# Routing gates scattered by adding indirect DMAs into a zeroed DRAM table, in place of one-hot matmuls (single core)

## The chip, the core and the metric

The kernel runs on one core of one Trainium2 chip. The metric is the device time of one execution in microseconds. The median of three runs of the kernel before is 1440.53 us (1440.34 to 1441.02).

## The reference, cut to what matters

A residual block over 512 frames of width 1024: RMSNorm, one input projection, pool mixers and attention with a forget gate, an output projection, then a retrieval over 16,384 single-neuron experts (PEER). All of it is float32. The part that the change touches is the retrieval:

```python
q = (ht @ w_query).reshape(T, PEER_HEADS, 2, PEER_QUERY // 2)        # 8 heads, 2 x 128
s1 = einsum('thc,kc->thk', q[:, :, 0], sub_keys[0])                   # 128 keys
s2 = einsum('thc,kc->thk', q[:, :, 1], sub_keys[1])
v1, i1 = top_k(s1, 16);  v2, i2 = top_k(s2, 16)
cand_s = v1[..., :, None] + v2[..., None, :]                          # 256 candidates
top_s, top_pos = top_k(cand_s, 16)                                    # 16 experts per head
expert_idx = i1 * 128 + i2 at top_pos
gates = softmax(top_s)
a = gelu(einsum('thkd,td->thk', expert_u[idx], x))
y = einsum('thk,thkd->td', gates * a, expert_v[idx])
```

So each frame uses 8 x 16 = 128 experts with a gate each. Two heads of one frame may pick the same expert, and then their gates add up.

## The kernel before

Weights stream in chunks of 128 x 1024 float32 (512 KB), numbered `n` over the whole kernel. SyncE (the SP queue) loads chunk `n` into a raw slot (3 slots; in the last stage 7). ScalarE rounds it to its high part (`hi_to`, L514), another engine subtracts to get the low part (L484 on GpSimd; in the last stage every fourth on VectorE, L1439), and TensorE multiplies in three passes (L748 to L750): high by high, high by low, low by high. Four pairs of high and low parts exist (`SPLIT`), so a split can be at most four chunks ahead of TensorE. `w_lo` counts the low parts and `w_used` the chunks that TensorE has finished; the raw slot comes free with the low part.

Stages in TensorE's order:

1. Mixers: projections, attention, pool mixers, output projection, norm (0 to some 180 us).
2. Query: 16 chunks of `w_query`, and the scores against the keys (to 306 us). `save_scores` moves the scores to SBUF.
3. Up: the product of all 16,384 rows of `expert_u` with frames 128 to 511 (`DT` = 384 frames), 4 chunks early and 124 in this stage (`up`). ScalarE applies the gelu (L683) and stores the result to the DRAM tensor `a_dram`.
4. Down: 32 quads of four chunks of `expert_v`. The weights of a quad are gates times `a_dram`: `load_quad` brings both from DRAM, VectorE multiplies (`product`, L1452), ScalarE and VectorE split (L728, L1458), TensorE accumulates in six PSUM banks.

Frames 0 to 127 take another way: GpSimd gathers the 128 picked rows of `expert_u` by indirect DMAs (L494; 128 rows of 4 KB for each, one per frame) into 8 buffers, VectorE takes a dot product of each with the frame (`dot`, L1300), and in the down stage 128 rows of `expert_v` are gathered in the same way and added (`add_row`, L1432).

VectorE does the top-k (`retrieve`), in 8 units of one block of 128 frames and 4 heads. Here all 8 units run first, with dots between from the fifth on; one softmax follows, and then the dense gate table of frames 128 to 511 is built. For each group of 4 frames VectorE makes one-hot rows of the two key indices (L1408), multiplies one by the gates (L1415), and TensorE multiplies the two (L1004), which gives the 128 x 128 gates of a frame in PSUM. ScalarE copies them to SBUF (L709), and four of the six parts of 64 frames go to DRAM (L718). These 96 groups lie inside 48 of the up chunks, two to a chunk.

GpSimd's instructions stand in one list by chunk number; `picks_after(n)` says which gathers follow chunk `n`. Every engine runs its list in order, so an instruction that waits holds back all that stand behind it.

Of the kernel before, what the change touches and what calls it, by code (L numbers as in the profile page):

```python
# [47 lines left out]
GROUP = 4  # L48
GROUPS = DT // GROUP
HALF = 64  # L50
HALVES = DT // HALF
KEPT = 2
SENT = HALVES - KEPT
HALF_GROUPS = HALF // GROUP
# [3 lines left out]
VRAW = 7  # L58


UPS_RETR, UPS_SOFT, UPS_GATE = 64, 6, 48
UP_SOFT = UP_EARLY + UPS_RETR
UP_GATE = UP_SOFT + UPS_SOFT
UP_REST = UP_GATE + UPS_GATE
CHUNK_GROUPS = GROUPS // UPS_GATE
DOTS_ROUND = 8
DOTS_RETR = 32
DOTS_WAIT, DOTS_SOFT = 5, 11
DOTS_GATE = DOTS_RETR + DOTS_SOFT
SPLITS_ON_POOL = True  # L70
PIECES = 8
# [4 lines left out]
C_ID, C_MASK, C_IOTA, C_BLOCK, C_ONES, C_CNT = 0, 128, 256, 384, 512, 640  # L76
N_CONST = 704
# [5 lines left out]
def program(nc, xvT, wst, consts, w_pool, keysT, uT, u, v, out):  # L83
    g_dram = nc.dram_tensor("gates_dram", (SENT, P, NCH, HALF), F32, kind="Internal").ap()
    a_dram = nc.dram_tensor("a_dram", (NCH // 2, P, 2, DT), F32, kind="Internal").ap()
    f_dram = nc.dram_tensor("forget_dram", (HEADS, T), F32, kind="Internal").ap()
    v_rows = v.rearrange("c p n -> (c p) n")
    xT = xvT[:, N_VEC:].rearrange("p (k t) -> p k t", t=T)
    ctx = ExitStack()
    with ctx:  # L90
# [11 lines left out]

        edge = ExitStack()
# [9 lines left out]
        dense.close()  # L113


        late = ExitStack()
        xraw = sb("xraw", [P, VRAW - RAW, D], F32, late, "right")
        gt = [sb(f"gt{i}", [P, SENT, QUAD * HALF], F32, late, "right") for i in (1, 2)]
        wf = [sb(f"wf{i}", [P, QUAD, DT], F32, late, "right") for i in (1, 2)]
        Wh = [sb("Wh1", [P, QUAD, DT], F32R, late, "right")]  # L120
        Wl = [sb("Wl1", [P, QUAD, DT], F32R, late, "right")]

# [29 lines left out]
        mixers.close()  # L152


        ups = ExitStack()
        gbuf = sb("gbuf", [P, 2, NCH, HALF], where=ups)
        act_a = sb("act_a", [P, 2, 2, DT], where=ups)
        picked = sb("picked", [P, ROWS, D], where=ups)
        picks = sb("picks", [P, PICKS], U32, ups)
        pick_a = sb("pick_a", [P, PICKS], where=ups)  # L160
        gates = ExitStack()
        oh = sb("oh", [P, 2, 2, GROUP, P], where=gates)
        sel = sb("sel", [P, 3, TB, PH, TOPK], where=gates)
        slotT = sb("slotT", [P, 2, DT], where=gates)
        junk = sb("junk", [P, D], BF16, gates)
        gates.close()
        gt.insert(0, sb("gt0", [P, SENT, QUAD * HALF], where=ups))
        wf.insert(0, sb("wf0", [P, QUAD, DT], where=ups))
        Wh.insert(0, sb("Wh0", [P, QUAD, DT], F32R, ups))
        Wl.insert(0, sb("Wl0", [P, QUAD, DT], F32R, ups))  # L170
        ups.close()
# [18 lines left out]
        gr = sb("gr", [P, TB, PH], where=retr)  # L190
        retr.close()


        y = gbuf[:, 0, :, :].rearrange("p c t -> p (c t)")
# [5 lines left out]
        GP = 2  # L200
        SS, PV = 2, 3
        S_BANK, PT_BANK = 4, 6
        GATE_BANK, IOTA_BANK = 4, 5
# [15 lines left out]
        w_hi, w_lo, w_used, pool_split = sem("w_hi"), sem("w_lo"), sem("w_used"), sem("pool_split")  # L219
        blockr_ready, sq_hi, sq_lo = sem("blockr_ready"), sem("sq_hi"), sem("sq_lo")  # L220
# [18 lines left out]
        tr_ready, tr_saved = sem("tr_ready"), sem("tr_saved")  # L239
        oh_ready, oh_used, gp_used = sem("oh_ready"), sem("oh_used"), sem("gp_used")  # L240
        gp_stored = [sem("gp_stored0"), sem("gp_stored1")]
# [13 lines left out]


        FREE_BANKS = 2
# [85 lines left out]
        def lows(n):  # L343

            q, c = divmod(n - V_W, QUAD)
            return n + 1 if n < V_W else q + 1 if by_dve(n) else V_W + (QUAD - 1) * q + c + 1
# [11 lines left out]
        def picks_after(n):  # L358

            retr = [j for j in range(DOTS_RETR) if n == UP_W + 16 + j * 4 // 3]  # L360
            soft = [DOTS_RETR + i for i in range(DOTS_SOFT) if n == UP_W + UP_SOFT - 5 - UP_EARLY + i]
            gates = [DOTS_GATE + i for i in range(PICKS - DOTS_GATE)
                     if n == UP_W + UP_GATE - 1 - UP_EARLY + 7 * i // 12]
            downs = [PICKS + i for i in range(PICKS) if n == (V_W + i - 2 if i >= ROWS else V_W - 2 + i // 2)]
            return retr + soft + gates + downs
# [9 lines left out]
        def _(sp):  # L375
# [9 lines left out]

            def load_quad(q):
# [10 lines left out]
                sp.dma_start(gt[s][:, :, :], g_dram[:, :, chunks, :].rearrange("h p c t -> p h (c t)"))\  # L397
                  .then_inc(gt_in[s], 16)
# [15 lines left out]
            for n in range(1, END_W):  # L414
                if n == 4:
                    sp.dma_start(wp[:, :, :], w_pool).then_inc(in_pool, 16)
                    sp.dma_start(keys[:, :, :], keysT).then_inc(in_keys, 16)
# [1130 lines left out]
```

## Time and profile before

| | |
|---|---|
| median of three runs | 1440.53 us |
| the profiled execution's own time | 1441.41 us |
| its span, first to last instruction | 1439.4 us |
| TensorE busy | 1431.6 us (99%), granted clock 1.00 throughout |
| VectorE busy | 1133.4 us (79%) |
| GpSimd busy | 979.8 us (68%) |
| ScalarE busy | 574.4 us (40%) |
| DMA | 381.57 MB, mean 265 GB/s |

The profile gives busy time by engine and by group of instructions, what each engine waited for, and the chain of work that ended last. The span is shorter than the execution's own time by 2.0 us, which lies around the first and last instruction. "PE" is TensorE's matmuls, "PEld" its weight loads, "DVE" VectorE, "ACT" ScalarE, "POOL" GpSimd, and "SPq" the queue of SyncE.

### The profile page before, as it was taken

The page shows a single profiled execution, that of the slowest core. Times are in us where ns is not written, and L with a number is a line of the kernel's source. Part 1 is how long each engine was busy: PE and PEld are TensorE (multiplying, and loading weights), DVE is VectorE, ACT ScalarE, POOL GpSimd, SP SyncE. Part 2 cuts the span into 40 slices and gives each one's busy share as a digit, 9 for nine tenths or more (in the row PEclk, how much of TensorE's full clock was granted, in tenths as well). Part 3 has the DMA queues.
Part 4 walks back from the last instruction along what each step waited for, and adds up shares of the span by engine and source line. Part 5 has one row for each costly group of instructions (what it writes and reads, how often), then busy time and mean ns, then how long its engine had stood idle before and what let it go on. Part 6 is the DMA issues. An engine that isn't in the chain of part 4 may idle for free.

```text
span 1439.4 us, 20447 instructions
## 1 busy us (share of the span) xinstructions
PE 1431.6 (99%) x7551; PEld 1277.2 (89%) x7551; DVE 1133.4 (79%) x1876; ACT 574.4 (40%) x799; POOL 979.8 (68%) x533
## 2 busy tenths in 40 slices
PE   9999999999999999999999999999999999999998
PEld 7766798899999999999999999888888888888887
DVE  6678551769999999699999995498777777777775
ACT  5775453333333333444444444333333333333332
POOL 3421544346888788866766675599887888878883
PEclk9999999999999999999999999999999999999999
DMA  6221332235778888989999986998888888888883
GB/s 227 103 89 45 103 113 100 89 100 184 251 262 268 273 272 273 348 281 364 355 360 355 372 296 230 371 383 340 346 346 346 327 326 345 344 341 328 331 302 117
DMA packets 122293, 381.57 MB, mean 265 GB/s; under 512 B 11768, under 2 KB 28280, under 8 KB 122240
## 3 DMA queue, kind: packets, MB, share of 16 engines
q1 hardware_dynamic: 70384, 202.69, 39.5%
q0 software_dynamic: 36864, 134.23, 25.3%
q10 hardware_dynamic: 14992, 44.06, 7.8%
q8 instruction: 18, 0.29, 0.1%
q14 instruction: 35, 0.29, 0.1%
HBM read 336.89 MB, written 44.06 MB: 265 GB/s over the span
## 4 chain that ended last, share of the span: by engine, by line
PE 95%; DVE 2%; DMA 1%; ACT 1%; issue 0%; SPq 0%; DVEq 0%
PE bank L748 28%; PE bank L749 28%; PE bank L750 28%; PE bank L1004 6%; PE bank L936 1%; DMA wf<-a_dram 1%; PE bank L884 1%; PE bank L907 0%; PE wide L896 0%; DVE pad L1235 0%; PE bank L815 0%; PE wide L815 0%; PE bank L826 0%; PE bank L822 0%; PE wide L822 0%
## 5 line engine op out<-in xcount | busy, mean ns | idle before, releaser
L484 POOL TENSOR_TENSOR wl<-raw,wh 128x1024 fp32r<-128x1024 f32 x208 | 507.7, 2442 | 277.7 <-ACT wh L514 275.1
L748 PE MATMUL bank<-hh,wh 128*128 128x384 f32 (+1 forms) x1184 | 416.2, 352 | 0.2 <-DVE hl L1251 0.2
L749 PE MATMUL bank<-hl,wh 128*128 128x384 f32 (+1 forms) x1184 | 406.4, 343 | 0.0
L750 PE MATMUL bank<-hh,wl 128*128 128x384 f32 (+1 forms) x1184 | 406.4, 343 | 0.0
L748 PE MATMUL bank<-wh,Wh 128*128 128x512 f32 x768 | 299.0, 389 | 0.7 <-DVE Wl L1458 0.7
L750 PE MATMUL bank<-wh,Wl 128*128 128x512 f32 x768 | 298.8, 389 | 0.0
L749 PE MATMUL bank<-wl,Wh 128*128 128x512 f32 x768 | 298.8, 389 | 0.0
L514 ACT ACTIVATE wh<-raw 128x1024 fp32r<-128x1024 f32 (+1 forms) x217 | 227.8, 1050 | 141.4 <-PE bank L750 136.4
L748 PEld LDWEIGHTS bank<-hh,wh 128*128 128x128 f32 x1184 | 222.8, 188 | 7.9 <-DVE hl L1251 0.6
L749 PEld LDWEIGHTS bank<-hl,wh 128*128 128x128 f32 x1184 | 222.8, 188 | 7.1 <-issue 0.2
L750 PEld LDWEIGHTS bank<-hh,wl 128*128 128x128 f32 x1184 | 222.3, 188 | 7.6
L494 POOL DMA_INDIRECT picked<-v_dram,picks x128 | 200.5, 1567 | 24.9 <-issue 21.7
L748 PEld LDWEIGHTS bank<-wh,Wh 128*128 128x128 f32 x768 | 144.1, 188 | 30.9 <-issue 1.2
L750 PEld LDWEIGHTS bank<-wh,Wl 128*128 128x128 f32 x768 | 144.1, 188 | 30.1
L749 PEld LDWEIGHTS bank<-wl,Wh 128*128 128x128 f32 x768 | 144.1, 188 | 29.8
L1300 DVE SCALAR_TENSOR_TENSOR junk<-picked,wide 128x1024 bf16<-128x1024 f32 x128 | 155.1, 1212 | 12.3 <-DMA picked<-u_dram,picks 10.1
L1432 DVE SCALAR_TENSOR_TENSOR wide<-picked,pick_a,wide 128x1024 f32<-128x1024 f32 x128 | 163.8, 1280 | 0.5
L484 POOL TENSOR_TENSOR wl<-xraw,wh 128x1024 fp32r<-128x1024 f32 x54 | 131.1, 2428 | 43.5 <-ACT wh L514 42.9
L514 ACT ACTIVATE wh<-xraw 128x1024 fp32r<-128x1024 f32 x72 | 76.4, 1061 | 199.1 <-PE bank L750 181.9
L683 ACT ACTIVATE act_a<-bank 128x384 f32<-128x384 f32 x124 | 61.0, 492 | 224.8 <-PE bank L750 210.9
L494 POOL DMA_INDIRECT picked<-u_dram,picks x128 | 130.1, 1016 | 29.3 <-issue 14.1
L1408 DVE TENSOR_TENSOR oh<-bank,slotT 128x1024 f32<-128x1024 f32 x96 | 117.5, 1224 | 12.1 <-PE bank L1004 8.6
(200 smaller groups left out, 1628.6 us busy)
## 6 DMA issues: line engine op xcount, KB each, us to landing
raw<-uT_dram SPq DMA_DIRECT2D x128, 512.0 KB
xraw<-v_dram SPq DMA_DIRECT2D x72, 512.0 KB, 8.5
raw<-v_dram SPq DMA_DIRECT2D x56, 512.0 KB, 9.1
a_dram<-act_a ACTq DMA_DIRECT2D x64, 384.0 KB
wf<-a_dram SPq DMA_DIRECT2D x32, 768.0 KB, 6.8
raw<-wst_dram SPq DMA_DIRECT2D x40, 512.0 KB
gates_dram<-gbuf ACTq DMA_DIRECT2D x32, 512.0 KB
gt<-gates_dram SPq DMA_DIRECT2D x32, 512.0 KB, 4.0
```

The source lines that it names most:

```text
L484: pool.tensor_tensor(wl[:, n % SPLIT, :], raw_of(n), wh[:, n % SPLIT, :].bitcast(F32), ALU.subtract).then_inc(w_lo, 1)
L494: pool.indirect_dma_start(out=picked[:, j % ROWS, :], out_offset=None, in_=u if j < PICKS else v_rows, in_offset=bass.IndirectOffsetOnAxis ...
L514: act.activation(wh[:, n % SPLIT, part], raw_of(n)[:, part], ACT.Copy).then_inc(w_hi, 1)
L683: act.activation(a_of(j), bank[n % 2][:, 0:DT], ACT.Gelu).then_inc(out_done, 1)
L748: pe.matmul(dst, ah, bh, start=start, stop=False)
L749: pe.matmul(dst, ah, bl, start=False, stop=False)
L750: return pe.matmul(dst, al, bh, start=False, stop=stop)
L884: last = pe.matmul(bank[S_BANK + o][:, at:at + (b + 1) * P], qn[rows, c, b * P:(b + 1) * P], kn[rows, c, 0:(b + 1) * P], start=True, stop= ...
L1004: last = pe.matmul(bank[GP + of % 2][:, t * P:(t + 1) * P], oh[:, of % 2, 1, t, :], oh[:, of % 2, 0, t, :], start=True, stop=True)
L1300: dve.scalar_tensor_tensor(junk[:, :], picked[:, j % ROWS, :], 1.0, wide[:, :], ALU.mult, ALU.mult, accum_out=pick_a[:, j:j + 1]).then_inc ...
L1408: step(dve.tensor_tensor(oh[:, s], bank[IOTA_BANK][:, 0:P].unsqueeze(1).unsqueeze(1).broadcast_to(both), slotT[:, 0:2, at].unsqueeze(3).br ...
L1432: dve.scalar_tensor_tensor(wide[:, :], picked[:, j % ROWS, :], pick_a[:, i:i + 1], wide[:, :], ALU.mult, ALU.add).then_inc(first_added, 1)
```

## The change

- The gate table `g_dram` is now a full table of 128 x 128 x 384 floats (25.2 MB) in DRAM. SP zeroes it with 32 DMAs (`clear`), two ahead of each of the weight loads 5 to 20; the source is a zeroed tile of 256 floats, which later holds the keys, so the load of the keys moves from chunk 4 to chunk 24 and waits for all clears.
- The one-hots, the matmuls of L1004 with their nine transposes, ScalarE's copies and the stores of the gates go away. In their place VectorE computes the table position of each gate (`spots`, in `center`), and GpSimd issues 384 indirect DMAs (`scatter`), each of which adds one float for each of 128 frames to the table. They go 16 at a time, one head of one block; before the next head of the block GpSimd waits until all earlier ones of that block have landed.
- The softmax is done by unit, right behind its retrieval (`center`, `exponentials`, `normalize`); the order of the units is new (`UNITS`).
- GpSimd splits no up chunk any more. VectorE does all 124 low parts (`split_up`), one for each 2,700 elements of its other work (`work`, `spend`), and the rest behind the retrieval.
- No dot stands inside the retrieval. Behind it stand four splits with three dots, the last softmax, and then the remaining splits with 117 dots spread over them; eight dots stand among the first two products of the down stage.
- GpSimd's order in the up stage: scatters of six units (`SENDERS`), with 8 row gathers behind the third head of (2, 1) and 3 behind each head of (3, 1); then the other 108 row gathers (`send_gates`).
- `load_quad(0)` stands four chunks before the down stage on SP's queue and waits for all scatters. In the down stage the first rows start later and go at nine rows to eight chunks; the gelu of the dots and the product with the gates come behind quad 1.

```diff
+            def clear(i):
+                size = NCH // CLEARS
+                sp.dma_start(g_dram[:, size * i:size * (i + 1), :]...,
+                             blank.unsqueeze(1).broadcast_to([P, size * DT // BLANK, BLANK])).then_inc(cleared, 16)
...
                 if q == 0:
-                    sp.wait_ge(oh_used, GROUPS)
-                    sp.wait_ge(pick_ready, 1)
-                    for half in range(2):
-                        sp.wait_ge(gp_stored[half], 16 * PIECES * (SENT // 2))
+                    sp.wait_ge(sel_ready, len(SOFT))
+                    for b in range(DB):
+                        sp.wait_ge(scattered[b], 16 * PICKS)
...
+            def scatter(b, h):
+                for k in range(TOPK * h, TOPK * h + TOPK):
+                    pool.indirect_dma_start(out=g_flat, out_offset=bass.IndirectOffsetOnAxis(
+                                                ap=spots[:, b - 1, k:k + 1], axis=0),
+                                            in_=sel[:, 2, b, h, k % TOPK:k % TOPK + 1], in_offset=None,
+                                            compute_op=ALU.add).then_inc(scattered[b - 1], 16)
+            def send_gates():
+                rows = 0
+                pool.wait_ge(cleared, 16 * CLEARS)
+                for i, (b, hg) in enumerate(SENDERS):
+                    pool.wait_ge(spots_ready, i + 1)
+                    pool.wait_ge(sel_ready, SOFT.index((b, hg)) + 1)
+                    for h in range(4 * hg, 4 * hg + 4):
+                        if h:
+                            pool.wait_ge(scattered[b - 1], 16 * TOPK * h)
+                        scatter(b, h)
+                        for j in range(rows, rows + ROWS_BESIDE[i][h % 4]):
+                            row(j)
+                        rows += ROWS_BESIDE[i][h % 4]
+                for j in range(rows, PICKS):
+                    row(j)
...
+            def split_up():
+                n, splits = UP_W + splits, splits + 1
+                dve.wait_ge(w_hi, made_hi(n))
+                dve.tensor_tensor(wl[:, n % SPLIT, :], raw_of(n), wh[:, n % SPLIT, :].bitcast(F32), ALU.subtract)\
+                   .then_inc(u_lo, 1)
+            def spend(elements):
+                if owed is not None:
+                    owed += elements + HEAD
+                    if owed >= SHARE:
+                        owed -= SHARE
+                        split_up()
...
+            for u in UNITS:
+                n = DOTS_UNIT if u[0] > 1 else 0
+                if u == UNITS[1]:
+                    owed = -24000
+                retrieve(*u, tuple(range(dots, dots + n)), before)
+                before = None
+                if u in SOFT:
+                    center(u)
+                    before = u
+            for i in range(4):
+                split_up()
+                if i < 3:
+                    dot(dots + i)
+            dots += 3
+            normalize(before)
+            ups_left, dots_left = NCH - UP_EARLY - splits, PICKS - DOTS_LATE - dots
+            for i in range(ups_left):
+                split_up()
+                for j in range(dots + i * dots_left // ups_left, dots + (i + 1) * dots_left // ups_left):
+                    dot(j)
```

The constants are `UNITS = ((1, 0), (0, 0), (1, 1), (0, 1), (2, 0), (2, 1), (3, 0), (3, 1))`, `ROWS_BESIDE = ((0, 0, 0, 0), (0, 0, 0, 0), (0, 0, 0, 0), (0, 0, 8, 0), (0, 0, 0, 0), (3, 3, 3, 3))`, `SHARE, HEAD = 2700, 150`, `DOTS_LATE = 8`, `DOTS_UNIT = 0`.

## Rows read from the trace of the kernel before

**Rows 1.** The page: the span, busy time by engine, granted clock in slices.

```profile
span 1439.4 us, 20447 instructions
...
PE 1431.6 (99%) x7551; PEld 1277.2 (89%) x7551; DVE 1133.4 (79%) x1876; ACT 574.4 (40%) x799; POOL 979.8 (68%) x533
...
PEclk9999999999999999999999999999999999999999
```

**Rows 2.** The page: the chain that ended last, by line.

```profile
PE bank L748 28%; PE bank L749 28%; PE bank L750 28%; PE bank L1004 6%; PE bank L936 1%; DMA wf<-a_dram 1%; PE bank L884 1%; PE bank L907 0%; PE wide L896 0%; DVE pad L1235 0%; PE bank L815 0%; PE wide L815 0%; PE bank L826 0%; PE bank L822 0%; PE wide L822 0%
```

**Rows 3.** The chain in order of time: start, duration, what (first groups of gates).

```profile
599.61 0.89 PE bank L1004 x8
602.58 0.89 PE bank L1004 x8
```

**Rows 4.** Groups of instructions by line and form: busy us, mean ns, idle before.

```profile
L1300 DVE SCALAR_TENSOR_TENSOR junk<-picked,wide 128x1024 bf16<-128x1024 f32 x128 | 155.1, 1212 | 12.3 <-DMA picked<-u_dram,picks 10.1
L1408 DVE TENSOR_TENSOR oh<-bank,slotT 128x1024 f32<-128x1024 f32 x96 | 117.5, 1224 | 12.1 <-PE bank L1004 8.6 <-ACT bank L700 2.4
L1415 DVE TENSOR_TENSOR oh<-oh,bank 128x512 f32<-128x512 f32 x96 | 65.6, 683 | 0.4
```

**Rows 5.** Timeline of ScalarE: gelu of up chunks, first and last.

```profile
310.59 0.49 ACT L683 ACTIVATE act_a<-bank 128x384 f32<-128x384 f32 x1 [3.56 <-PE bank L750]
314.69 0.49 ACT L683 ACTIVATE act_a<-bank 128x384 f32<-128x384 f32 x1 [2.66 <-PE bank L750]
318.91 0.49 ACT L683 ACTIVATE act_a<-bank 128x384 f32<-128x384 f32 x1 [2.78 <-PE bank L750]
...
909.01 0.49 ACT L683 ACTIVATE act_a<-bank 128x384 f32<-128x384 f32 x1 [1.29 <-PE bank L750]
```

**Rows 6.** Timeline of VectorE: ends of the first two units of the retrieval.

```profile
286.30 2.35 DVE L1364 TENSOR_REDUCE sel<-hit 128x64 f32<-128x1024 f32 x2
...
333.40 2.35 DVE L1364 TENSOR_REDUCE sel<-hit 128x64 f32<-128x1024 f32 x2
```

**Rows 7.** One line's instructions, whole span: VectorE's low parts, ns min/median/max.

```profile
L1439 DVE TENSOR_TENSOR wl<-raw,wh x14: 1226/1226/2958, 933.7 to 1420.6; 128x1024 fp32r<-128x1024 f32 x14
```

**Rows 8.** One line's instructions: GpSimd's indirect DMAs, ns min/median/max.

```profile
L494 POOL DMA_INDIRECT picked<-u_dram,picks x128: 937/960/1895, 364.6 to 870.3; - x128
L494 POOL DMA_INDIRECT picked<-v_dram,picks x128: 941/1704/2427, 892.3 to 1415.9; - x128
```

**Rows 9.** Timeline of GpSimd: two gathers back to back.

```profile
892.33 0.96 POOL L494 DMA_INDIRECT picked<-v_dram,picks  x1
893.59 0.94 POOL L494 DMA_INDIRECT picked<-v_dram,picks  x1 [0.30 <-issue]
```

**Rows 10.** Stretches, instructions of L494 alone: POOL busy us (x count), clock, DMA share, GB/s.

```profile
340.00:567.00 227.00, 43.88 (x38) 1.00 0.78 259
599.00:880.00 281.00, 75.24 (x79) 1.00 0.92 336
```

**Rows 11.** Stretches, all engines: busy us (x count) each, clock, DMA share, GB/s.

```profile
12.00:58.00 46.00, 46.00 (x204) 36.39 (x203) 29.67 (x43) 29.02 (x44) 19.69 (x10) 1.00 0.41 147
...
700.00:820.00 120.00, 120.00 (x810) 120.00 (x809) 114.26 (x153) 53.80 (x82) 81.40 (x55) 1.00 0.98 362
...
909.00:1437.00 528.00, 526.02 (x2336) 435.48 (x2334) 400.40 (x258) 177.65 (x160) 420.14 (x215) 1.00 0.84 326
```

**Rows 12.** DMA issues: what, queue, count, size, us to landing; and GpSimd's queue: packets, MB, share.

```profile
q0 software_dynamic: 36864, 134.23, 25.3%
...
nf<-forget_dram ACTq DMA_DIRECT2D x8, 256.0 KB, 4.2
...
out_dram<-gbuf SPq DMA_DIRECT2D x2, 256.0 KB, 2.6
```

More of the change, by code:

```diff
@@ L101, in program @@
         identr = sb("identr", [P, P], F32R)
+        blank = keys[:, :, :].rearrange("p a k -> p (a k)")
         edge = ExitStack()
@@ L356, in landed, with rows_after, adds_to @@
             return (raw_in[n % RAW], 16 * (n // RAW + 1)) if n < V_W else (v_in[c % VRAW], 16 * (c // VRAW + 1))
[L358 to L365, printed above, removed]
+        def rows_after(c):
+            return [i for i in range(ROWS, PICKS) if c == ROWS + (i - ROWS) * 8 // 9]
+        def adds_to(q):
+            return min(PICKS, 9 * q // 2 - 3)
         def row_in_x(k):
@@ L450, in _, with row @@
         def _(pool):
-            for n in range(END_W):
+            def row(j):
+                if j == 0:
+                    pool.wait_ge(picks_ready, 1)
+                if j >= PICKS + ROWS:
+                    pool.wait_ge(first_added, j - PICKS - ROWS + 1)
+                elif j >= ROWS:
+                    pool.wait_ge(dots_done, j - ROWS + 1)
+                k = j % PICKS
+                pool.indirect_dma_start(out=picked[:, j % ROWS, :], out_offset=None, in_=u if j < PICKS else v_rows,
+                                        in_offset=bass.IndirectOffsetOnAxis(ap=picks[:, k:k + 1], axis=0))\
+                    .then_inc(row_in[j % ROWS], 16)
+            def scatter(b, h):
[19 more added lines that the diff above has]
+                    row(j)
+            for n in [n for n in range(END_W) if not UP_W <= n < V_W]:
+                if n == V_W:
+                    send_gates()
                 if n == 0:
@@ L1290, in _, with work @@
                        .then_inc(att_lo, 1)
+            splits, owed = 0, None
+            def split_up():
+                nonlocal splits
+                n, splits = UP_W + splits, splits + 1
[3 more added lines that the diff above has]
+            def spend(elements):
+                nonlocal owed
+                if owed is not None:
[3 more added lines that the diff above has]
+                        split_up()
+            def work(elements, instruction):
+                step(instruction)
+                spend(elements)
             def dot(j):
@@ new lines, in normalize @@
+            def normalize(u):
+                b, hg = u
+                heads = slice(0, PH) if b == 0 else slice(4 * hg, 4 * hg + 4)
+                n = heads.stop - heads.start
+                assert splits >= EXP_UPS.get(u, 0)
+                dve.wait_ge(ge_ready, SOFT.index(u) + 1)
+                work(n * TOPK, dve.tensor_reduce(gs[:, b, heads], ge[:, b, heads, :], AX.X, ALU.add))
+                fence()
+                work(n, dve.reciprocal(gr[:, b, heads], gs[:, b, heads]))
+                fence()
+                dve.tensor_tensor(sel[:, 2, b, heads, :], ge[:, b, heads, :],
+                                  gr[:, b, heads].unsqueeze(2).broadcast_to([P, n, TOPK]), ALU.mult)\
+                   .then_inc(sel_ready, 1)
@@ L1305, in retrieve @@
+            def retrieve(b, hg, dots, before):
                 heads = slice(4 * hg, 4 * hg + 4)
@@ L1498, in _constants @@
     c[:, C_ONES:C_ONES + P] = 1.0
+    for b in range(DB):
+        c[:, C_TOK + b] = P * b + p
     for g, w in enumerate(WINDOWS):
```

433 lines of the change are left out of this document (184 added, 249 removed).

## Prediction

> **What bounds the kernel now.** I read the page first: TensorE is busy for 1431.6 of 1439.4 us at a granted clock of 1.00 in every slice, while VectorE has 306 us to spare and GpSimd 460 [rows 1]. The chain that ended last says the same: it lies on TensorE's matmuls nearly from end to end, and 6% of it is L1004, the gate matmuls [rows 2]. So time can be taken away only from TensorE's own list, as long as nobody makes it wait. In order of time the chain shows the gates as pieces of 0.89 us, one for each of the 96 groups [rows 3, 4]. ScalarE's gelus give the pace of an up chunk without gates: (318.91 - 310.59) / 2 = 4.16 us; the last one stands at 909.0 [rows 5]. Then I looked at what would take over the work. The groups of L494 say what an indirect DMA costs GpSimd, and the stretches say how full the DMA engines are: 0.98 of their time and 362 GB/s between 700 and 820 us, where weights, rows and gates move together [rows 8 to 11].
>
> **What is removed.** 96 x 0.89 = 85.4 us of matmuls and 1.0 us of transposes (nine of 0.11 us, the same length as one of the eight pieces of a group) leave TensorE's list: 86 us. The floor, if nobody waits, is 1439.4 - 86 = 1353 us, with the up stage over at 909 - 86 = 823. VectorE loses 117.5 + 65.6 = 183 us of one-hots [rows 4].
>
> **VectorE.** It gains 124 low parts of 1.23 us [rows 7], 152 us, less than it loses, and its units become shorter, since GpSimd's subtractions no longer run beside them. By the code's rule (one split for 2,700 elements; a unit has some 29,000) there are 66 splits at the end of the eighth unit and 70 after the four behind it; 54 are left with 117 dots, 2.17 to a split. A unit without GpSimd beside it takes about 27 us (the first one's 5 us of top-k for each of two groups, and 17 for the rest), with 11 splits 41 us, with the small softmax about 44. TensorE takes 46 us for 11 chunks. Both keep pace, so I cost this at nothing in the middle. At the beginning it isn't nothing: the first split stands at the end of the second unit, at about 317 us, where TensorE wants it at 306; but what sets the end is GpSimd, below, so these 11 us are covered.
>
> **The clears.** 25.2 MB go out beside the early loads. Between 12 and 58 us the core moves 147 GB/s at a share of 0.41 [rows 11]. Ten of the sixteen pairs fall there: 15.7 MB, 342 GB/s more, 489 in all against the 362 that the fullest stretch carries. That leaves 5.8 MB, 16 us of backlog. A load is asked for some three chunks before it is needed, which is about as much. The cost is 0 to 16 us; I take 5.
>
> **The scatters, the term that decides.** The trace has no scatter. The nearest row is the gather: also one instruction for 128 frames with an index each. It takes 0.94 to 0.96 us wherever nothing is in its way, and two back to back stand 1.26 us apart [rows 8, 9]. In the retrieval the mean is 43.88 / 38 = 1.15 us, in the gate stage 75.24 / 79 = 0.95 [rows 10]. A scatter moves 4 bytes instead of 4 KB for each index. If the issue costs what the bytes cost, it may be far below 0.9 us; if it goes by the index, it is the same; an add may cost more. Bounds: below 0 (an issue that is hidden wholly), by the nearest rows 0.94; above, 1.90, the longest gather of `expert_u`. I take 1.26, since the row's flat 0.94 to 0.96 over gathers in busy and idle DMA looks like a price by index. The slower mean in the retrieval (some 190 scatters, +0.2 each, 38 us) and the wait instruction that stands between two gathers and not between two scatters (up to 0.3 each) go in opposite directions, and I take neither.
>
> Before a head GpSimd waits for all earlier ones of the block. 21 heads have such a wait; in four of them row gathers lie over it, 17 are bare. A small store lands 2.6 us after its issue, a busy one 4.2 [rows 12]; I take 2.6: 44 us. The Trainium skill (DMA: Bandwidth & Descriptors, Anatomy of one DMA) gives a fixed cost of about 2.0 us to a GpSimd DMA, most of it the receipt from the target memory; by that this term would be 34 us and the time 10 us less.
>
> The first scatter can start when unit (1, 0) is done (the first unit of before ends at 288.6 [rows 6]), plus `center`, the first half of the next unit and the softmax: 288.6 + 13.4 = 302, with the clears' 5 us 307. Later units come every 46 us, and 64 scatters with four waits take 64 x 1.26 + 4 x 2.6 = 91. So GpSimd falls behind from its second unit on and waits for nobody: 307 + 384 x 1.26 (484) + 44 + 20 row gathers at 1.26 (25) = 860 us for the last scatter.
>
> **Who waits for it.** VectorE does splits and dots in one list, and the dots need rows that GpSimd issues behind the scatters. Row 0 comes at about 640 us instead of the 600 at which VectorE wants it; row 8 only after four heads of (3, 1), near 780. The 20 rows beside the scatters carry VectorE to split 78. There it stands until 860, and TensorE with it, with 46 of 124 chunks to go, where before it would be well into them. That is the wait which takes the place of the gate matmuls.
>
> Behind it the DMA engines are the limit: 100 rows (52.4 MB), 42 chunks of weights (22.0) and 46 halves of a 384 KB store (9.0) are 83.4 MB, at 362 GB/s [rows 11] 230 us. TensorE's 46 x 4.16 = 191, VectorE's 100 x 1.30 + 46 x 1.2 = 185 and GpSimd's 100 x 1.26 = 126 lie under it. The up stage ends at 860 + 230 + 4 = 1094 instead of 909.
>
> The rest of the span stays: 1439.4 - 909.0 = 530 us. In the down stage a quad must now move 6.03 MB (gates and `a_dram` 1.57, weights 2.10, 4.5 rows 2.36) in 16.4 us, 368 GB/s against 326 now; by the ceiling of 362 that is 0.3 us a quad, 8 us at most, of which I take none.
>
> **Sum.** 1094 + 530 = 1624, about 185 us more than the profiled 1439.4. The execution's own time is 2 us above its span and 0.9 above the median of the runs, so I say 1625.
>
> In general the time is 765 + the end of the scatters. It equals the time before at 675, which is a scatter of (675 - 307 - 69) / 384 = 0.78 us.
>
> **Rivals.**
> - *Cheap scatters.* If an issue goes by its bytes and costs 0.5 us, GpSimd keeps up with the units; the last softmax is ready at about 610, the last scatter done at 660, and the time 1425. Even a scatter for nothing leaves 610 + 18, and 1393, because the rows stay behind the scatters and the DMA ceiling takes 230 us. For it speaks that the bytes are a thousandth; against it, that the gather never falls below 0.937 us [rows 8]. It decides from 0.78 us down.
> - *An add has more descriptors.* A read of the table, a read of the source and a write are three where a gather has two. With 1.5 x 0.96 + 0.3 = 1.74 us a scatter the last one ends at 1044, and the time is 1809. The Trainium skill (Collectives: The Full Stack, The bandwidth ceiling: the fold count and why AG ≠ RS ≠ AR) says that an add in the DMA has two source reads with a descriptor each where a copy has one; no row here shows an add.
> - *The DMA engines are slower than the issue.* 128 single floats are 8 for each engine. On GpSimd's queue a packet takes 0.253 x 1439.4 x 16 / 36,864 = 0.158 us [rows 12], and 8 of them just 1.26 us. From there on the landing counts and not the issue; with two such turns for each float a scatter takes 2.5 us and the time is about 2110. Against it: those packets have 4 KB.
> - *TensorE's clock.* While TensorE stands still in the long wait, the clock may fall to the lower level, and at half speed a chunk takes 8.3 us. If it stayed there, 46 chunks would take 382 us instead of 230, and the time would be 1777. In the trace the clock never falls, since TensorE never rests.
>
> **How the numbers follow.** Forecast (issue by index, 1500 to 1750): 0.50. Three descriptors: 0.20. Slow DMA engines: 0.10. Clock: 0.05. Cheap scatters: 0.13. A case between, within 0.2% (about what a measurement of this kernel can tell from no change): 0.02. With 0.94 us a scatter and no gap the sum is 1502, with 1.90 it is 1870; the range goes from 1400, which takes in nearly all of the cheap scatters, to 1900, and leaves out the slow DMA engines and the edges of the others, in all some 0.17. Faster 0.13, same 0.02, slower 0.85.
>
> **What would show it.** In the profile after: the group of the scatters with 384 instructions and its mean (0.78 us is the turning point); GpSimd busy without a gap from 307 us to the last scatter; VectorE's dots waiting for the DMA of the rows, and TensorE's matmuls of L748 for VectorE's low parts, with 40 to 60 us lost before 660 and more up to the last scatter; a DMA share near 0.98 in the stretch behind it; no L1004. I am wrong if the scatters' mean lies under 0.8 us, if the clears hold up the mixers by more than 16 us, or if the wait before a head is many times 2.6 us.

## The result, and the profile after

The changed kernel takes 1982.45 us (median of 4 runs, 1977.43 to 1987.2) beside 1440.57 us for the kernel before: a ratio of 1.376, 95% interval [1.372, 1.380]. It is slower, as forecast, but by 542 us and not by 185; the time lies outside the range of 1400 to 1900.

The page of the changed kernel: span, TensorE, VectorE and GpSimd in 40 slices, the granted clock, DMA share, GpSimd's DMA queue, and the chain by line.

```profile
span 1985.2 us, 18841 instructions
...
PE 1384.2 (70%) x6774; PEld 1208.6 (61%) x6774; DVE 1009.6 (51%) x1819; ACT 535.6 (27%) x720; POOL 1307.4 (66%) x793
...
PE   9999997999992000023000224999889999999999
...
DVE  5775359988880000011000114888778666666662
...
POOL 3424435766667777677676777656579888888862
PEclk9999998999996555557555667999989999999999
DMA  9942323766663111143111436999999999999981
...
q0 software_dynamic: 92160, 134.46, 25.5%
...
POOL gates_dram L470 30%; PE bank L770 11%; PE bank L772 11%; PE bank L771 11%; DMA picked<-u_dram,picks 9%; DMA gates_dram<-sel,spots 3%; DVE junk L1308 2%; DMA raw<-v_dram 1%; POOL picked L463 1%; DMA raw<-wst_dram 1%; DMA nf<-forget_dram 1%; ACT pr L640 0%; PE bank L906 0%; PE bank L958 0%; ACT wh L551 0%
```

Against [rows 1] TensorE all but stands still from the 13th to the 24th slice (0 to 3 tenths), and VectorE with it. Only GpSimd works through it, and the DMA engines are at 0.1 to 0.4. The matmuls of the gates are gone (6774 instead of 7551 matmuls), and no L1004 is left; the chain, which in [rows 2] lay on TensorE nearly from end to end, now has 30% of the span in the scatters' instructions (L470). The same in the waits (engine, line, what it waited for: us in total, times, longest):

```profile
DVE junk L1308 <- DMA picked<-u_dram,picks: 610.4, 54, 281.8
...
PE bank L770 <- DVE wl L1284: 571.0, 12, 273.2
...
POOL gates_dram L470 <- issue: 211.7, 366, 4.8
...
POOL gates_dram L470 <- DMA gates_dram<-sel,spots: 40.0, 17, 4.1
```

TensorE (L770 to L772 are L748 to L750 of before) waits 571 us for VectorE's low parts in only 12 waits, the longest 273 us; VectorE stands at its dots (L1308) for rows that GpSimd has not yet asked for. The scatters, by their line (count, ns min/median/max, first and last start):

```profile
L470 POOL DMA_INDIRECT gates_dram<-sel,spots x384: 1539/1548/2659, 312.6 to 1206.7; - x192
```

A scatter is 1.55 us of GpSimd, never less than 1.539. The gathers of `expert_u` (L463) stayed at 936/944 ns (minimum and median), beside 937/960 in [rows 8]. And a stretch of GpSimd's timeline in which nothing else runs (start, duration, what, idle time before it and what ended that):

```profile
700.92 1.55 POOL L470 DMA_INDIRECT gates_dram<-sel,spots  x1 [1.71 <-DMA gates_dram<-sel,spots]
702.77 1.54 POOL L470 DMA_INDIRECT gates_dram<-sel,spots  x1 [0.30 <-issue]
704.62 1.55 POOL L470 DMA_INDIRECT gates_dram<-sel,spots  x1 [0.30 <-issue]
708.07 1.54 POOL L470 DMA_INDIRECT gates_dram<-sel,spots  x1 [1.90 <-issue]
709.91 1.55 POOL L470 DMA_INDIRECT gates_dram<-sel,spots  x1 [0.30 <-issue]
711.77 1.56 POOL L470 DMA_INDIRECT gates_dram<-sel,spots  x1 [0.30 <-issue]
713.64 1.56 POOL L470 DMA_INDIRECT gates_dram<-sel,spots  x1 [0.31 <-issue]
715.50 1.54 POOL L470 DMA_INDIRECT gates_dram<-sel,spots  x1 [0.30 <-issue]
717.35 1.55 POOL L470 DMA_INDIRECT gates_dram<-sel,spots  x1 [0.30 <-issue]
719.20 1.54 POOL L470 DMA_INDIRECT gates_dram<-sel,spots  x1 [0.30 <-issue]
722.90 1.55 POOL L470 DMA_INDIRECT gates_dram<-sel,spots  x1 [2.15 <-issue]
```

Three things are to be seen: a pitch of 1.85 us between two scatters, a longer pause (1.90, 2.15 us) after seven of them, and the wait ahead of a head (1.71). Over the whole span 51 of the 366 gaps called issue are longer than 0.8 us; they hold 115.6 of the 211.7 us, and 43 times out of 50 the next one comes seven scatters on.

What the stretches of the changed kernel say (us, then busy us and count of PE, PEld, DVE, ACT, POOL, then clock, DMA share, GB/s):

```profile
12.00:58.00 46.00, 42.67 (x178) 33.69 (x177) 26.79 (x40) 26.81 (x39) 17.30 (x9) 0.96 1.05 373
...
700.00:850.00 150.00, 0.00 (x0) 0.00 (x0) 0.00 (x0) 0.00 (x0) 105.07 (x68) 0.50 0.19 0
...
1215.00:1444.00 229.00, 208.66 (x1162) 203.81 (x1163) 182.61 (x262) 70.08 (x97) 140.41 (x111) 0.96 1.02 411
1444.00:1980.00 536.00, 531.55 (x2298) 432.34 (x2297) 342.21 (x234) 176.35 (x158) 413.58 (x219) 1.00 0.87 337
```

The clears fill the DMA engines in the first stretch, and TensorE loses 3.3 us in it, where it lost none in [rows 11]. From 700 to 850 us only scatters run; the clock of the idle TensorE is at the lower level there (0.50, 1.2 GHz) and back at 0.96 in the stretch in which it works again.

### The profile page after: what moved, and what is told of

Its sections match the earlier page's. It is cut to its first block, busy times and chain, and to the rows that moved or that the text cites. A ratio compares the mean times of both kernels' runs of the same rounds, so it can differ in the third digit from the quotient of the medians.

```text
span 1985.2 us, 18841 instructions
## 1 busy us (share of the span) xinstructions
PE 1384.2 (70%) x6774; PEld 1208.6 (61%) x6774; DVE 1009.6 (51%) x1819; ACT 535.6 (27%) x720; POOL 1307.4 (66%) x793
## 3 DMA queue, kind: packets, MB, share of 16 engines
q0 software_dynamic: 92160, 134.46, 25.5%
## 4 chain that ended last, share of the span: by engine, by line
PE 34%; POOL 31%; DMA 15%; issue 13%; DVE 5%; ACT 2%; SPq 0%; DVEq 0%; ACTq 0%; POOLq 0%
POOL gates_dram L470 30%; PE bank L770 11%; PE bank L772 11%; PE bank L771 11%; DMA picked<-u_dram,picks 9%; DMA gates_dram<-sel,spots 3%; DVE junk L1308 2%; DMA raw<-v_dram 1%; POOL picked L463 1%; DMA raw<-wst_dram 1%; DMA nf<-forget_dram 1%; ACT pr L640 0%; PE bank L906 0%; PE bank L958 0%; ACT wh L551 0%
## 5 line engine op out<-in xcount | busy, mean ns | idle before, releaser
L770 PE MATMUL bank<-hh,wh 128*128 128x384 f32 (+1 forms) x1184 | 420.4, 355 | 575.3 <-DVE wl L1284 571.0
L470 POOL DMA_INDIRECT gates_dram<-sel,spots x384 | 618.3, 1610 | 268.9 <-issue 211.7
L770 PEld LDWEIGHTS bank<-hh,wh 128*128 128x128 f32 x1184 | 228.0, 193 | 590.0 <-issue 574.0
L1308 DVE SCALAR_TENSOR_TENSOR junk<-picked,wide 128x1024 bf16<-128x1024 f32 x128 | 156.0, 1219 | 617.9 <-DMA picked<-u_dram,picks 610.4
L771 PE MATMUL bank<-hl,wh 128*128 128x384 f32 (+1 forms) x1184 | 415.7, 351 | 0.0
L772 PE MATMUL bank<-hh,wl 128*128 128x384 f32 (+1 forms) x1184 | 415.4, 351 | 0.0
L770 PE MATMUL bank<-wh,Wh 128*128 128x512 f32 x768 | 302.8, 394 | 9.3 <-DVE Wl L1483 7.7
L527 POOL TENSOR_TENSOR wl<-raw,wh 128x1024 fp32r<-128x1024 f32 x84 | 214.0, 2550 | 144.6 <-ACT wh L551 143.5
L772 PE MATMUL bank<-wh,Wl 128*128 128x512 f32 x768 | 302.1, 393 | 0.0
L772 PEld LDWEIGHTS bank<-hh,wl 128*128 128x128 f32 x1184 | 227.4, 192 | 8.7
L463 POOL DMA_INDIRECT picked<-u_dram,picks x128 | 155.2, 1213 | 96.5 <-DVE junk L1308 82.3
L527 POOL TENSOR_TENSOR wl<-xraw,wh 128x1024 fp32r<-128x1024 f32 x54 | 149.4, 2767 | 50.6 <-ACT wh L551 50.0
L463 POOL DMA_INDIRECT picked<-v_dram,picks x128 | 160.2, 1251 | 28.2 <-issue 23.8
L770 PEld LDWEIGHTS bank<-wh,Wh 128*128 128x128 f32 x768 | 144.8, 189 | 43.6 <-issue 8.5
L772 PEld LDWEIGHTS bank<-wh,Wl 128*128 128x128 f32 x768 | 144.8, 189 | 33.0
L1284 DVE TENSOR_TENSOR wl<-raw,wh 128x1024 fp32r<-128x1024 f32 x124 | 151.0, 1218 | 1.3 <-ACT wh L551 0.9
```

Source lines behind the costliest of these rows:

```text
L463: pool.indirect_dma_start(out=picked[:, j % ROWS, :], out_offset=None, in_=u if j < PICKS else v_rows, in_offset=bass.IndirectOffsetOnAxis ...
L470: pool.indirect_dma_start(out=g_flat, out_offset=bass.IndirectOffsetOnAxis(ap=spots[:, b - 1, k:k + 1], axis=0), in_=sel[:, 2, b, h, k % T ...
L527: pool.tensor_tensor(wl[:, n % SPLIT, :], raw_of(n), wh[:, n % SPLIT, :].bitcast(F32), ALU.subtract).then_inc(w_lo, 1)
L770: pe.matmul(dst, ah, bh, start=start, stop=False)
L771: pe.matmul(dst, ah, bl, start=False, stop=False)
L772: return pe.matmul(dst, al, bh, start=False, stop=stop)
```

## Experiments

Theory A is the one of the forecast with a larger price: the time is a constant plus the end of the scatters, and a scatter costs GpSimd what issuing it costs. The rivals are the DMA engines' own work, a price by bytes or by indices, and costs that have nothing to do with scatters (the clears, the order of the rows). "After" is the changed kernel in what follows.

**No scatters at all.** The loop waits for the units, but issues no scatter, and nothing waits for one. The gates are missing from the output.

```diff
-                        if h:
-                            pool.wait_ge(scattered[b - 1], 16 * TOPK * h)
-                        scatter(b, h)
...
-                    for b in range(DB):
-                        sp.wait_ge(scattered[b], 16 * PICKS)
```

> The changed kernel with no scatter and no wait for one; the 128 row gathers keep their places in GpSimd's list, and all frames behind the first 128 get no expert output (the table stays zero). Theory A (the scatters are the whole loss, all else of the change is sound): the rows come early, TensorE never waits long, the DMA ceiling holds the stretch behind the retrieval a little; 1375 to 1400 us, faster than before. Theory C (VectorE's splits inside the retrieval, the late dots or the clears cost much by themselves): above 1441 us.

Measured: 1425.15 us (1424.03 to 1425.62), ratio 0.989 [0.988, 0.991]. So the scatters and what waits for them are 557 us of after's 1982. But it is 25 us above the upper end of what was expected; the clears and the 32 bytes, below, account for most of that.

**Every second scatter.**

```diff
-                for k in range(TOPK * h, TOPK * h + TOPK):
+                for k in range(TOPK * h, TOPK * h + TOPK, 2):
```

> Only every second scatter (192 of 384; half of the gates are left out), the waits before a head adapted. Theory A: the time is the end of the scatters plus a constant (1985 - 1208 = 777), and a scatter costs 1.85 us plus one pause of some 2 us for each seven, 2.1 in all: 192 x 2.1 = 404 less, 1580 us (1560 to 1600). If what counts is the landing before each of the 21 heads and not the issue, the fall is under 200 us.

Measured: 1582.33 us (1579.11 to 1585.54), ratio 1.098. Half the scatters take away 400 us, 2.08 us for each of the 192. The instruction has the same 1539/1548 ns, and the last one starts at 807.0. A fall of under 200 us, the sign of the landings before the heads, is excluded.

**A plain write in place of the add.** The scatters write, so that where two experts of one frame meet in one entry only one gate would count.

```diff
-                                            in_=sel[:, 2, b, h, k % TOPK:k % TOPK + 1], in_offset=None,
-                                            compute_op=ALU.add).then_inc(scattered[b - 1], 16)
+                                            in_=sel[:, 2, b, h, k % TOPK:k % TOPK + 1], in_offset=None).then_inc(scattered[b - 1], 16)
```

> The scatters write instead of adding (gates of one expert picked by two heads are not added up). Theory A, an add has three descriptors where a copy has two: the instruction takes 0.94 to 0.97 us like a gather and the pause comes half as often, 1.24 + 0.14 = 1.4 us in place of 2.1, so 1985 - 384 x 0.7 = 1715 us (1680 to 1760). Theory B, it is the single floats scattered over DRAM: nothing moves, 1970 to 2000 us, and the instruction still takes 1.55 us.

Measured: 1713.65 us (ratio 1.189). Its scatters by line, and GpSimd's queue on its page (packets, MB, share):

```profile
L470 POOL DMA_INDIRECT gates_dram<-sel,spots x384: 952/958/2041, 314.5 to 930.7; - x192
...
q0 software_dynamic: 49152, 134.46, 20.8%
```

A plain scatter costs 0.958 us, the price of the gather (0.960 in [rows 8]), and the gap after it is the same 0.30. The add alone is worth 269 us. The packets count it too: the 256 gathers are 36,864 packets [rows 12], so 384 adding scatters made (92,160 - 36,864) / 384 = 144 each, the plain ones (49,152 - 36,864) / 384 = 32. A gather has 144 too (36,864 / 256), so an add stands out from a plain write by this count, but not from a gather. Of the long gaps 24 are left, instead of 51, and most of them (16 of 23) are fourteen scatters apart instead of seven.

**Half the descriptor memory.** GpSimd's descriptors for its DMAs go into a part of SBUF that the kernel sets to 2048 bytes. A larger one does not fit beside the kernel's tensors, so it was halved.

```diff
-                   dynamic_dma_scratch_size=2048)
+                   dynamic_dma_scratch_size=1024)
```

> Half the descriptor memory of GpSimd's DMAs (1,024 bytes in place of 2,048 for each partition; the full size doesn't leave room for a doubling). Theory A: the pause behind each seventh scatter is this memory being full, so it comes behind each third: 128 pauses instead of 55, 73 more of some 1.9 us, 140 us more, 2125 us (2080 to 2180). Rival: the pauses are the DMA engines falling behind the issue; then nothing moves, 1970 to 2000 us.

Measured: 2159.17 us, ratio 1.499, 177 us above after. The instruction stays at 1538/1550 ns. What changed are the pauses; GpSimd's timeline at the same place:

```profile
701.87 1.54 POOL L470 DMA_INDIRECT gates_dram<-sel,spots  x1 [0.31 <-issue]
705.24 1.55 POOL L470 DMA_INDIRECT gates_dram<-sel,spots  x1 [1.82 <-issue]
708.58 1.56 POOL L470 DMA_INDIRECT gates_dram<-sel,spots  x1 [1.80 <-issue]
710.45 1.56 POOL L470 DMA_INDIRECT gates_dram<-sel,spots  x1 [0.30 <-issue]
713.81 1.54 POOL L470 DMA_INDIRECT gates_dram<-sel,spots  x1 [1.81 <-issue]
```

They mostly come after one to three scatters instead of seven: 158 long gaps in place of 51, and 389.7 us of gaps in place of 211.7. So the pause of some 2 us is GpSimd waiting for room for descriptors. That the room comes free as earlier scatters finish is the likely reading; no row shows it. The time moved by what the gaps moved (178).

**Fewer indices in a scatter.** Each scatter writes the first 64, or the first 32, frames of its block; the gates of the others stay zero.

```diff
-                                                ap=spots[:, b - 1, k:k + 1], axis=0),
-                                            in_=sel[:, 2, b, h, k % TOPK:k % TOPK + 1], in_offset=None,
+                                                ap=spots[0:64, b - 1, k:k + 1], axis=0),
+                                            in_=sel[0:64, 2, b, h, k % TOPK:k % TOPK + 1], in_offset=None,
```

> Each scatter writes the gates of frames 0 to 63 of a block alone (64 indices in place of 128); the gates of the other frames stay zero in the table. Theory A (a scatter costs GpSimd by the number of descriptors it has to make, and the pause after every seventh is the queue's memory being full): the instruction falls from 1.55 to 0.65 to 0.85 us, the pauses come after every 13th or 14th, so a scatter costs about 1.2 us in place of 2.33, and the kernel takes 1540 to 1600 us. Theory B (a scatter has a fixed price for the instruction, whatever it carries): 1.55 us again, and 1950 to 1990 us.

> The same with 32 indices a scatter (frames 0 to 31 of a block). Theory A: the instruction takes 0.35 to 0.55 us, hardly a pause, the last scatter comes before 700 us, and the kernel is close to the one without any scatter (1425), at 1430 to 1480 us. With this, 128, 64 and 32 indices lie on one line: a fixed part and a price for each index. Theory B: 1.55 us, 1950 to 1990 us.

Measured: 1890.05 and 1829.36 us. The scatters of 64, and of 32 indices (two kernels, one row each):

```profile
L470 POOL DMA_INDIRECT gates_dram<-sel,spots x384: 1403/1411/2413, 312.9 to 1109.7; - x192
```

```profile
L470 POOL DMA_INDIRECT gates_dram<-sel,spots x384: 1311/1318/2394, 314.8 to 1051.8; - x192
```

Theory A's price by index fell: 128, 64 and 32 indices cost 1.548, 1.411 and 1.318 us. A fit by eye is 1.25 us for the instruction and 2 to 3 ns for an index; theory B, a fixed price, was nearer, though its times (1950 to 1990) were 60 us and more too high. Over the 384 scatters the instructions fell from 618 to 568 and 544 us and the gaps from 212 to 174 and 140, so a part of both does go by the indices. The queue counts 80 and 48 packets a scatter, always the indices and 16 more, and the long gaps are 36 and 18. (They don't go by the packets alone: the plain scatter, with 32 packets, had 24.) So an adding scatter of a quarter of the size still costs 85% of the instruction. That also removes the rival of slow DMA engines: with a third of the packets (48 against 144) the issue is only 15% shorter.

**Row gathers between the scatters.** The other order: one gather of a row of u after every second scatter from the third group of heads on, 104 in place of 20.

```diff
+                    if beside and k % 2 and beside[0] < 104:
+                        row(beside[0])
+                        beside[0:1] = [beside[0] + 1]
...
-                        scatter(b, h)
-                        for j in range(rows, rows + ROWS_BESIDE[i][h % 4]):
-                            row(j)
-                        rows += ROWS_BESIDE[i][h % 4]
-                for j in range(rows, PICKS):
+                        scatter(b, h, beside if i >= 2 else None)
+                for j in range(beside[0], PICKS):
```

> The same scatters, but 104 of the 128 gathers of rows of u are put between them (one after every second scatter, from the third group of heads on) in place of 20. Theory A (the tail after the last scatter is the gathers and dots that waited behind it, only in part): a gather put there lengthens GpSimd's way by about 1.25 us, so the last scatter comes 84 x 1.25 = 105 us later, near 1315, but the chunks left over then come without a wait for their rows; what was 777 us from the last scatter to the end is 530 to 560, and the kernel takes 1840 to 1890 us. Theory B (the 230 us in which the rest of the chunks is loaded and multiplied after the last scatter are set by the DMA engines alone): the tail stays at 760 to 780 us and the kernel takes 2080 to 2100 us.

Measured: 1897.45 us, ratio 1.317 [1.314, 1.320]; 85 us less than after, 7 us above theory A's end. The last scatter ends at 1300 us, 92 later than in after, and from there to the end it is 595 us and not 777 (530 to 560 were expected). Theory B's unchanged tail is excluded. Of the order behind the retrieval, then, 85 us were to be had back; the other 457 lie elsewhere.

**The clears alone.** The kernel before with the 32 clears of a table that nobody reads, and the load of the keys held behind them.

```diff
+                if CLEAR_W <= n < CLEAR_W + CLEARS // 2:
+                    clear(2 * (n - CLEAR_W))
+                    clear(2 * (n - CLEAR_W) + 1)
+                if n == KEYS_W:
+                    sp.wait_ge(cleared, 16 * CLEARS)
+                    sp.dma_start(keys[:, :, :], keysT).then_inc(in_keys, 16)
```

> The kernel before, with the 32 clears of a table (which nothing then reads) between its first loads, and the load of the keys held until they have landed. Theory A (the clears cost 10 us in the stretch in which the DMA engines are full, and nothing else): 1448 to 1453 us, ratio 1.005 to 1.009, with a matmul of 512 columns still at 389 to 390 ns. Theory B (the clears or the table also are what makes every matmul 2 to 3% slower): 1470 to 1485 us, with 394 to 395 ns. Theory C (the clears are hidden): 1438 to 1443 us.

Measured: 1447.89 us, ratio 1.0056 [1.0040, 1.0073]: 7 us, at the lower end of theory A's times. Its 512-column matmuls keep their 389 ns. Between 20 and 60 us it moves 393 GB/s at a share of 1.07, and TensorE is busy for 37.16 of 40 us.

**Thirty-two bytes.** In after, and in each kernel so far made from it, the 512-column matmuls of the down stage took 393 to 395 ns where the kernel before has 389 (and those of the query's second and third pass 395 where it has 390), at the same granted clock of 1.00: 218 to 220 of them fit into 50 us of the down stage, and 222 or 223 before. The clears did not do it (389 ns above). What differs for these operands is their place. The table of constants grew from 704 to 707 values; a filler behind it keeps the sum at a whole number of 512-byte lines, but the allocator rounds each tensor up to 32 bytes, and 707 values plus 29 of filler end 32 bytes later than 704 plus 32. Every tensor on the left side of SBUF has moved. Two kernels try it, in opposite directions: the kernel before with the filler shortened by 8 values, and the kernel without scatters with its constants padded to 720.

```diff
-        sb("to_line", [P, (-LEFT_EDGE // 4 - N_CONST) % (LINE // 4)])
+        sb("to_line", [P, (-LEFT_EDGE // 4 - N_CONST) % (LINE // 4) - 8])
```

```diff
-N_CONST = 704 + DB
+N_CONST = 704 + 16
```

> The kernel before with one edit: the unused filler behind the constants is 32 bytes shorter, so that every tensor allocated on the left side of SBUF (the weight buffers raw, wh, wl among them) lies 32 bytes lower than it did. The table of constants of the changed kernel is 3 values longer (707 in place of 704), and the filler made up for that in values but not for the rounding up to 32 bytes, so there the same tensors lie 32 bytes higher. Theory A (the 512-column matmuls of the changed kernel are slower, 395 ns in place of 389, since their operands lie off the line): matmuls of 512 columns at 392 to 396 ns here too, 218 to 220 matmuls in 50 us of the down stage in place of 222 or 223, and 1450 to 1460 us. Theory B (the slower matmul comes from something else of the change, its traffic or its order): 389 ns, 222 or 223, and 1440 to 1442 us.

> The changed kernel without its scatters and without the wait for them (the gates are missing from the output), as in the run at 1425 us, with the table of constants padded to 720 values, which puts the tensors behind it back where they lie in the kernel before. Theory A (operands off the line): matmuls of 512 columns at 389 to 390 ns, and 1408 to 1416 us. Theory B (something else): 393 to 395 ns and 1424 to 1426 us.

Measured: the shifted kernel before 1457.82 us, ratio 1.0121 [1.0103, 1.0139]; the padded kernel without scatters 1408.36 us, 16.8 below the one at 1425.15. A stretch of the down stage in each, first the shifted kernel before, then the padded one without scatters:

```profile
1000.00:1050.00 50.00, 50.00 (x218) 40.63 (x217) 37.23 (x24) 16.95 (x16) 39.99 (x22) 1.00 0.86 334
```

```profile
1000.00:1050.00 50.00, 50.00 (x222) 41.40 (x221) 33.18 (x24) 17.91 (x16) 44.69 (x24) 1.00 0.94 362
```

218 matmuls against 222 with TensorE busy all of the time and the clock at 1.00 in both. The place of the tensors costs 17 us, in a kernel of which nothing else was changed, and moving them back gives 17 us to another. (The profiled execution of the shifted kernel was its fastest, 1452.7 us, so its trace shows less than the median.)

**The whole changed kernel with padded constants, and with the rows between too.** Both have the second edit of the last pair; the second kernel also has the mixed order.

> The whole changed kernel, with its table of constants padded to 720 values, so that the tensors behind it lie as in the kernel before. If the 17 us that this gave to the kernel without scatters are the price of the matmuls that bound the first 300 and the last 530 us, they are given back here too: 1964 to 1972 us, with 389 to 390 ns a matmul of 512 columns. If they are hidden behind the scatters here, the part before the last scatter is hidden (it starts at 312 in place of 303), and only the down stage gains: 1972 to 1978 us.

> The two repairs of the changed kernel together: 104 row gathers between the scatters, and the constants padded to 720 values. The first gave 1897.5; with 12 to 17 us of the second: 1880 to 1886 us. Nothing in either brings it near the kernel before, since GpSimd still has 384 scatters at 1.55 + 0.30 us and their pauses.

Measured: 1958.75 us (1956.06 to 1964.5), 23.7 below after, more than either forecast: the first scatter starts at 308.6 instead of 312.6, the last at 1189.9 instead of 1206.7. Some of that is less waiting between the scatters (206.4 and 37.3 us in place of 211.7 and 40.0); whether the matmuls' pace or chance in the pauses gave it is open. With both repairs 1879.14 us, a microsecond below what was expected. That is still 439 us above the kernel before: nothing found here saves the change.

## Why the prediction was wrong

By its own steps:

- **The form of the sum was right.** "The time is 765 + the end of the scatters": the last one ends at 1208.3, the span at 1985.2, so the constant is 777. In the kernels with half the scatters, plain scatters, half the descriptor memory and 64 or 32 indices it lies between 775 and 778, so it holds while the end of the scatters moves from 809 to 1378. GpSimd falls behind from the second unit on, VectorE stands at its dots and TensorE at the low parts that L770 needs, as said; 47 low parts were left at the last scatter, where the forecast had 46 chunks.
- **"384 x 1.26 (484)" is the step that failed.** Measured: 618.3 us in the instructions and 211.7 in the gaps between them, 830 us, or 2.16 for each. That is 346 of the 361 us by which the sum of the span was short. In its parts: 384 x 1.55 = 595 for the instruction; 23 more for those that took longer than the median, 22 of them before 650 us, the part with the retrieval in it; 366 gaps of 0.30 = 110; and about 100 for the long pauses beyond that (51 pauses, 115.6 - 51 x 0.30). The plain write shows where 1.26 came from and what it missed: [rows 8, 9] price a *write* by index to within 2 ns (0.958 + 0.30), and an *add* takes 0.59 us more. The 384 plain scatters took 406.0 us and their gaps 158.1, in all 564. So 266 of the 346 us are the add; the other 80 would have been missed with a plain write as well: 38 for instructions slower than the median, which the forecast worked out and left aside against the missing wait instruction, whose absence saved nothing (the gap stayed at 0.30), and some 47 for pauses, on a base of 478 where 484 was said. The row was also read as a price by index. For the add that is wrong, as about 1.25 of its 1.55 us are fixed; the gather and the plain write were not run with fewer indices.
- **The rival "an add has more descriptors" came nearest to the price of a scatter.** It had 1.74 us where the pitch without pauses is 1.85. Its time of 1809 us is 173 short; the 2110 us of "slow DMA engines" are only 128 too long, but by luck: between 700 and 850 us the DMA engines are at a share of 0.19, so as a throughput they are out. The pauses were in no rival. The reason of three descriptors is only half borne out. The Trainium skill (Collectives: The Full Stack, The bandwidth ceiling: the fold count and why AG ≠ RS ≠ AR) says that an add reads two sources with a descriptor each, where a copy has one. The runs agree so far that adding scatters mostly pause for room after every seventh and plain ones after every fourteenth. But the longer instruction does not come from a number of packets: an adding scatter of 32 indices has 48 and takes 1.318 us, while a gather has 144 and takes 0.94 to 0.96.
- **The head waits.** "17 bare waits of 2.6, 44 us": 40.0 us in 17 waits, 2.35 each. Here the Trainium skill (DMA: Bandwidth & Descriptors, Anatomy of one DMA), with about 2.0 us for a DMA's fixed cost, would have given 34; the trace lies between the two.
- **The start.** 307 was said, 312.6 measured. The misplaced operands are 4.0 of these 5.6 us, since it starts at 308.6 when padded; the clears cost 7 us by themselves where 5 were taken.
- **The rows beside.** "20 x 1.26 = 25": what is left of the 895.7 us from the first scatter's start to the last one's end, after 618.3, 211.7 and 40.0, is 25.7. But it is the time of 17 gathers, 1.5 each: the last three of the 20 stand behind the last head.
- **Behind the last scatter.** "230 + 4" to the end of the up stage: the last gelu of an up chunk starts at 1435.7, 227 after it. The sum came out, but by two errors against each other: the engines moved 411 GB/s and not 362, and 94 MB (229 us x 411) and not 83.4. Of the 11 MB more, 6 are rows: 111 of `expert_u` were still to be gathered, not 100. That 362 was no ceiling could be seen before: from 935.6 to 971.6 us the kernel before moved 383 GB/s at a share of 0.97.
- **The rest of the span.** 530 was said, 549 measured: some 7 for the misplaced operands (padded it is 542.7). The other 12 lie mostly at the head of the down stage, whose loads came late behind the rows: TensorE waits 3.2 and 4.8 us ahead of its first matmul there, its granted clock is 0.50 from 1436 to 1447 us, and ScalarE waits 27.9 us in four pieces for chunks of `expert_v`. How they divide was not taken apart.
- **The clock** did fall to 0.50 with TensorE idle, and was back to 0.96 in the stretch where it worked: it did not stay at the lower level, as the rival's 1777 us needed. What the fall cost in the first microseconds of each restart was not measured.

So, of 542 us: with neither scatters nor misplacement the change would be at 1408.36, 32 below the kernel before (the clears' 7 included; the forecast's case of a scatter for nothing said 1393). The misplacement adds 17, and the scatters 557, of which the add itself, over a write, is 269.

Even the span of that kernel, 1406.2, is 53 above the floor of 1353. Of these, 23 us stand ahead of the first gelu of an up chunk (334.0, before 310.6). TensorE waits 11.1 us there for VectorE's first low part, at 324.1; the forecast had these 11 us and called them covered by GpSimd, which holds only while the scatters set the end. The up stage has 19 more (531.4 us where 909.0 - 310.6 - 86 = 512.4 were to be had), and the rest of the span 10.

## What to carry to other kernels

Price an indirect DMA by its own kind and not by its bytes: here an instruction of 128 indices cost GpSimd about 1 us as a gather or a write and 1.55 as an add, and behind it stood 0.3 us and, with 2048 bytes of descriptor memory, a pause of 2 us every seven adds; 384 of them with their gaps are 830 of this kernel's 1985 us. When work is moved to a serial issuer, its end is what the rest waits for, so the work that others need (here the rows) belongs between its instructions and not behind them. And when a tensor at the bottom of SBUF changes its length, look at the matmul count of a stretch that is full before and after: a shift of 32 bytes cost this kernel 1.2% of its time.

## What the hardware did that was not expected

- An adding scatter takes GpSimd 1.55 us for 128 indices, 1.41 for 64 and 1.32 for 32; a plain one of 128 takes 0.96.
- With 2048 bytes for descriptors GpSimd pauses for about 2 us after some seven adding scatters of 128, with 1024 bytes after one to three.
- A plain scatter of 128 values was 32 packets on the queue, an adding one 144, one for each index and 16 more; a gather of 128 rows had 144 as well.
- With the tensors on the left side of SBUF 32 bytes lower (1457.82 us, 1440.62 without) or 32 bytes higher (1425.15, 1408.36 without) than where the kernel before has them, 512-column matmuls are slower, and the kernel takes 1.2% longer. The up stage's 384-column matmuls kept their pitch (193 of each kind in 100 us in both kernels). Which tensor it is, and why, was not taken apart.
- The DMA engines moved 411 GB/s behind the last scatter, where the fullest stretch of [rows 11] had 362.
